# Order of the first loads, tile order in the convolution layers' first panels, and order of two vector operations in the joints

### What is the reference?

```python
def first_block(x, ...):                 # two layers
    for layer in range(2):
        f = swiglu(rms_norm(x, g[0]), ...);  x = x + 0.5 * rms_norm(f, g[1])
        h = rms_norm(x, g[2])
        m = mixer_ab(h, ...) if layer % 2 == 0 else mixer_c(h, ...)
        x = x + rms_norm(m, g[3])
        f = swiglu(rms_norm(x, g[4]), ...);  x = x + 0.5 * rms_norm(f, g[5])
    return x

def second_block(x, mem, ...):           # two layers, then a last rms_norm
    for l in range(2):
        x = x + hybrid_mixer(rms_norm_2(x, mix_norm[l]), ...)
        x = x + memory_cross_attention(rms_norm_2(x, mem_x_norm[l]), mem, ...)
        x = x + conv_gated_ffn(rms_norm_2(x, ffn_norm[l]), ...)
    return rms_norm_2(x, final_norm)

def conv_gated_ffn(h, w_up, conv_w, conv_b, w_down):
    a = h @ w_up                         # 1024 -> 2 * 2816
    a = ...                              # 3-tap convolution along the tokens
    return (silu(gate) * val) @ w_down
```

### Which lines change?

At the start, the first panel's two weight pieces are loaded behind the first two planes of X, ahead of the other six and of the constants; TensorE and VectorE no longer wait for the constants before the first panel, but TensorE right behind it and VectorE at the second phase; and ScalarE runs one square root on a constant before it waits for its first load. In the convolution layers' first panels TensorE does all eight planes of the first tile, with the norm's sums, and then the second tile, where it took both tiles plane by plane. In the joints the first plane's residual add stands right behind its product, where it stood behind the second plane's product.

```diff
@@ first_tiles
             apart = late(n)
-            pe.wait_ge(S("w_lo"), p.N + tiles)
-            for k in range(DT):
+            by_tile = early(n) and tiles > 1
+            if by_tile:
+                for i in range(tiles):
+                    feature_hi(pe, p, i, h_hi, range(DT), True, i, fresh=h_fresh(n))
+                    if i == 0:
+                        norm_add(pe, p, n, DT - 2)
+                        norm_add(pe, p, n, DT - 1)
+            else:
+                pe.wait_ge(S("w_lo"), p.N + tiles)
+            for k in () if by_tile else range(DT):
@@ post_dve
-                if k > 0:
+                if k == 0:
+                    add(0)
+                elif k > 1:
                     add(k - 1)
@@ ffn_pe
             panels(pe, g, lambda p: first_tiles(pe, p, b["norm"], 2), 0, 1)
+            if b["norm"] == 0:
+                pe.wait_ge(S("const_loaded"), 16)
@@ sync: the first loads
             for i in range(DT // 2):
                 sp.dma_start(X[:, 2 * i:2 * i + 2, :], dram["x"][:, 2 * i:2 * i + 2, :]).then_inc(S(f"x_loaded{i}"), 16)
+                if i == 0:
+                    load_pieces(sp, group(plan[0][3], "ffn", 0), lambda e, s_: dram["ffn_gu"][0, e, :, PIECE * s_:PIECE * s_ + PIECE], 0, 1)
@@ scalar
             act.wait_ge(S("eps_set"), 4)
+            nc.scalar.activation(AS[:, 0, 0:1], eps[:, 1:2], ACT.Sqrt).then_inc(S("table_ready"), 1)
+            act.wait_ge(S("table_ready"), 1)
             act.wait_ge(S("vec_loaded"), 16)
@@ vector
-            dve.wait_ge(S("const_loaded"), 16)
             split_lo(dve, 0, 0, 0)
             split_lo(dve, 1, 0, 1)
             for pos, (kind, idx, n, b) in enumerate(plan):
                 where = group(b, kind, len(GROUPS[kind]) - 1)
+                if pos == 1:
+                    dve.wait_ge(S("const_loaded"), 16)
@@ tensor
-            pe.wait_ge(S("const_loaded"), 16)
```

More of the change, by code:

```diff
@@ L199, in panels, with load_pieces @@
                 e += 1
-        def load_pieces(sp, where, src):
+        def load_pieces(sp, where, src, start=0, count=None):
             def one(p):
@@ L210, in one @@
                     sp.dma_start(d, w).then_inc(S(f"raw_loaded{p.nslot(s_)}"), 16)
-            panels(sp, where, one)
+            panels(sp, where, one, start, count)
         def split_hi(act, slot, half, m):
@@ L626, in ffn_sp @@
         def ffn_sp(sp, idx, b):
-            load_pieces(sp, group(b, "ffn", 0), lambda e, s_: dram["ffn_gu"][idx, e, :, PIECE * s_:PIECE * s_ + PIECE])
+            load_pieces(sp, group(b, "ffn", 0), lambda e, s_: dram["ffn_gu"][idx, e, :, PIECE * s_:PIECE * s_ + PIECE],
+                        int(b["norm"] == 0))
             load_pieces(sp, group(b, "ffn", 1), lambda e, s_: dram["ffn_dn"][idx, e, :, PIECE * s_:min(PIECE * s_ + PIECE, FT * 128)])
```

### What did one profiled run look like?

How to read it: one execution, slowest core, us unless ns; L and a number is a source line. 1 busy time by engine, 2 the same in 40 slices (tenths; PEclk the granted TensorE clock), 3 DMA queues, 4 the chain that set the end, 5 groups by cost and what they waited for, 6 DMA issues and landing times.

```text
span 3695.2 us, 54759 instructions
## 1 busy us (share of the span) xinstructions
PE 3520.4 (95%) x21540; PEld 2923.2 (79%) x21540; DVE 1977.4 (54%) x2724; ACT 1474.0 (40%) x2212; POOL 20.6 (1%) x38
## 2 busy tenths in 40 slices
PE   7999995799999999999999999999999998989998
PEld 6888775678887888897778888778788896778887
DVE  4442469854434443335754424856677348557753
ACT  3332432243323332335643324655444247454432
POOL 0000000000000000000000000000000000000000
PEclk9999996699999999999999999999999999999999
DMA  3223220022232223222022233012233330222232
GB/s 121 96 95 97 77 74 9 2 80 96 96 94 83 96 96 96 82 91 75 18 80 96 95 97 93 30 40 83 90 100 94 96 97 13 69 81 91 96 98 90
DMA packets 84098, 296.08 MB, mean 80 GB/s; under 512 B 9504, under 2 KB 9504, under 8 KB 83680
## 3 DMA queue, kind: packets, MB, share of 16 engines
q1 hardware_dynamic: 82512, 288.24, 24.4%
q0 software_dynamic: 1424, 5.51, 0.5%
HBM read 291.61 MB, written 2.10 MB: 79 GB/s over the span
## 4 chain that ended last, share of the span: by engine, by line
PE 87%; DVE 7%; ACT 2%; issue 2%; DMA 1%; SPq 0%; DVEq 0%; ACTq 0%
PE PS L254 22%; PE PS L245 22%; PE PS L246 22%; PE PS L343 2%; PE PS L346 2%; PE PS L344 2%; PE PS L996 2%; PE PS L1007 1%; PE PS L1020 1%; PE PS L377 1%; DVE H_LO L470 1%; DVE WK L2556 1%; DVE WLO L221 1%; ACT WHI L217 1%; PE PS L384 1%
## 5 line engine op out<-in xcount | busy, mean ns | idle before, releaser
L245 PE MATMUL PS<-WK_R,WHI 128*128 128x512 f32 (+1 forms) x3680 | 1430.6, 389 | 16.4 <-DVE WLO L221 7.5
L246 PE MATMUL PS<-WK_R,WLO 128*128 128x512 f32 (+1 forms) x3680 | 1425.0, 388 | 0.0
L221 DVE TENSOR_TENSOR WLO<-RAW,WHI 128x1024 fp32r<-128x1024 f32 x563 | 689.0, 1224 | 1203.2 <-ACT WHI L217 1200.6
L217 ACT ACTIVATE WHI<-RAW 128x1024 fp32r<-128x1024 f32 x563 | 596.0, 1059 | 997.2 <-PE PS L254 822.3
L245 PEld LDWEIGHTS PS<-WK_R,WHI 128*128 128x128 f32 x3680 | 692.5, 188 | 168.6 <-issue 23.3
L246 PEld LDWEIGHTS PS<-WK_R,WLO 128*128 128x128 f32 x3680 | 692.5, 188 | 140.7 <-issue 0.7
L254 PE MATMUL PS<-H_LO,WHI 128*128 128x512 f32 x2680 | 673.1, 391 | 4.7 <-DVE H_LO L470 4.5
L254 PEld LDWEIGHTS PS<-H_LO,WHI 128*128 128x128 f32 x2680 | 502.0, 188 | 118.3 <-DVE H_LO L470 15.9
L254 PE MATMUL PS<-HID_LO,WHI 128*128 128x512 f32 x1056 | 263.2, 389 | 0.0
L254 PEld LDWEIGHTS PS<-HID_LO,WHI 128*128 128x128 f32 x1056 | 197.9, 188 | 40.9
L1188 DVE SCALAR_TENSOR_TENSOR SC<-SC,VEC 128x511 f32<-128x511 f32 x176 | 132.2, 751 | 110.5 <-ACT SC L1155 98.6
(11 more groups left out here) (378 smaller groups left out, 3559.0 us busy)
## 6 DMA issues: line engine op xcount, KB each, us to landing
RAW<-in_ffn_gu SPq DMA_DIRECT2D x176, 512.0 KB, 3.4
RAW<-in_f_up SPq DMA_DIRECT2D x88, 512.0 KB, 3.6
RAW<-in_ffn_dn SPq DMA_DIRECT2D x64, 512.0 KB, 3.5
RAW<-in_c_in SPq DMA_DIRECT2D x32, 512.0 KB, 3.4
RAW<-in_f_dn SPq DMA_DIRECT2D x32, 512.0 KB, 3.5
RAW<-in_ffn_dn SPq DMA_DIRECT2D x32, 384.0 KB, 3.1
RAW<-in_a_in SPq DMA_DIRECT2D x22, 512.0 KB, 3.5
RAW<-in_b_out SPq DMA_DIRECT2D x16, 512.0 KB, 3.6
```

The source lines that it names most:

```text
L217: nc.scalar.activation(WHI[:, slot, :], RAW[:, slot, :], ACT.Copy).then_inc(S("w_hi"), 1)
L221: nc.vector.tensor_tensor(WLO[:, slot, :], RAW[:, slot, :], WHI[:, slot, :].bitcast(F32), ALU.subtract).then_inc(S("w_lo"), 1)
L245: pe.matmul(o, WHI[:, slot, w], hi(k), start=(first and b_ == 0), stop=False)
L246: pe.matmul(o, WLO[:, slot, w], hi(k), start=False, stop=False)
```

### What were the times without the change?

| | before |
|---|---|
| median of 3 runs | 3700.81 us (3695.28 to 3701.74) |
| profiled execution, time | 3697.01 us |
| profiled execution, span | 3695.2 us |
| TensorE matmul busy | 3520.4 us, 95% of the span |
| VectorE busy | 1977.4 us, 54% |
| ScalarE busy | 1474.0 us, 40% |
| mean granted TensorE clock | 0.977 of full speed |
| DMA, mean over the span | 80 GB/s |
| share of the chain that ended last | PE 87%, DVE 7%, ACT 2%, issue 2%, DMA 1% |

### What was predicted before the run?

The prediction took TensorE to bound the kernel, busy for 95% of the span. It summed 8 us at the start, 15 in two convolution layers and 0.5 in the joints, about 23.5 off 3700.8, to 3677 us, range 3668 to 3687.

### Did it help?

New time over old: 0.9942, so faster.

The changed kernel takes 3677.82 us (median of five, 3672.12 to 3684.08) beside 3700.81 us before (median of five, 3695.28 to 3703.41). The ratio is 0.9942, with a 95% interval of 0.993 to 0.9953: 21.5 us faster by the ratio, 23.0 by the medians. The two profiled executions have spans of 3695.2 and 3670.2 us, 25.0 us apart.

The account below looks back on a forecast made before the run.

Parts of the forecast that it names:

- 8 us at the start: Kernel start: weight pieces behind X's first two planes and an early table load bring the first matmul forward, 8 us off.
- 15 in the two convolution layers: Convolution layers' first panels: going tile by tile, TensorE goes on at once, about 7.5 us off each layer, 15 for two.
- 0.5 in the joints: Joints: the first add moves earlier, the second plane comes no sooner; 0.1 to 0.5 us each for some of six.
- 15.5 us of TensorE's work: Convolution layer's first panel: 12.5 us of matmuls plus some 3 us of sums and the spread, where it took 22.8.
- 0.26 us for a matmul: Convolution layer's first panel: each of 48 matmuls was put at 0.26 us, 12.5 us together.
- The slow clock: Convolution layers' first panels: after TensorE's stop the first dozen matmuls run slowly; no separate size was given.
- 1.4 MB: Kernel start: the data said to come ahead of the weight pieces, some 1.4 MB instead of about 4.3 MB.
- The other side: Start, convolution layers and joints: start and both layers gain nothing, each joint loses one 0.68 us operation; 3705 us.

### Why the prediction held, and where its terms were off

The prediction was 3677 us in a range of 3668 to 3687, faster with a chance of 0.93; measured are 3677.82 us and a ratio of 0.9942 (0.993 to 0.9953). It summed 8 us at the start, 15 in the two convolution layers and 0.5 in the joints. That the time came within 1 us is partly luck. Read from the two traces the three terms are 8.3, 17.0 and 0.6 us, 25.9 in all and 2.4 above the sum, while the medians stand 23.0 apart; stages that no edit touches drift by as much, and the five times of the changed kernel spread over 12 us.

**Main cause: the convolution layers' first panels.** With only that order changed the kernel took 0.996 of the time before (0.9945 to 0.9975), 14.8 us less, and each of the two layers reaches its down weights 8.3 to 9.4 us earlier (8.62 and 8.37 with the whole change). The panel used to wait for both weight pieces, though the first tile needs one. Tile by tile, the stop shrinks from 5.74 to 0.94 us at the first layer and from 5.27 to 0.51 at the second.

**The step that failed is the size of that term.** The prediction estimated 15.5 us of TensorE's work where it had taken 22.8, and so about 7.5 us for each layer (its own two figures differ by 7.3); measured in the second layer are 14.23 us against 22.63, and over the whole layers 8.4 to 8.6. Its 0.26 us for a matmul came from a group of eight low-part products, whose 2.09 us run to the end of the last one. A matmul stands in the trace with 0.39 us, but in an unbroken stream the next one starts 0.228 us behind it, and over 48 of them that is 1.5 us less. It had also not named the third saving. In the second layer the 8.40 us are 4.76 of stop, 2.39 of slow clock and 1.31 of waiting for the last low-part planes, which had stood behind the norm's reciprocal, which had stood behind sums that came late in the plane order. With the clock held up by a fill but the old order kept, the stretch behind the first twelve matmuls stayed at 12.1 us; with the new order it took 10.9. The 15 us were 17.0.

**The slow clock, argued in the prediction, is shown.** It said that the first dozen matmuls ran slowly after the stop. With the panel's wait for both pieces kept, but five constant matmuls put ahead of it, that dozen took 2.86 us instead of 5.22 at a granted clock of 1.00 instead of 0.50, and the layers reached their down weights 2.83 and 2.45 us earlier. Without such a fill the dozen took 4.3 to 5.3 us in six layers of three profiles, so the slow clock cost between 1.5 and 2.4 us, by the execution.

**The start.** It said 8 us, with a first matmul near 10.5 us; the profile has 11.38, and the first layer's down weights 8.28 us earlier. With only the start changed the ratio was 0.9983 (0.9974 to 0.9993) and the profile shows 6.74 us. The first piece was there at 7.71 and 8.39 us where 7 to 8 were said, but the second, which the first matmul also waits for, about 1.3 us behind it. The estimate had left that out: by the sizes of the transfers its 1.4 MB hold one weight piece and its 4.3 MB of before hold two; with two it is 1.9 MB. Of the 8.28 us, 7.48 are the earlier first matmul; from there to the second panel it took 0.7 us less than before, with fewer matmuls at the slow pace. The 8 us stand within what the landing varies by: over all seven profiles the down weights begin 8.0 us earlier with the new order of loads, in the mean. That the table load left the path is seen in its row, at 0.75 us instead of 13.91; it is 1.28 us long. The Trainium skill, "ScalarE: Activation LUTs", section "What ACT_TABLE_LOAD costs", gives about 1283 ns for it, and the trace agrees.

**The joints.** It said that the first plane comes sooner, the second does not, and 0.5 us come of it. With only that changed, 0.48 us came in the joint into the attention mixer and in that into the first hybrid mixer, whose first panels are laid out by tokens, and 0.12 to 0.14 us went in each joint into a feed-forward layer. That all planes behind the first come a little later, 0.12 to 0.13 us, and that this is lost in the feed-forward layers, was not in it. The 0.5 us came out at 0.6, but as a sum of gains and losses where it had put gains alone.

**The other side did not come about.** It was that TensorE stops again inside the first tile and its clock falls all the same, that the weights gain nothing in the queue they share with X, and that each joint loses an operation of 0.68 us, for 3705 us. But TensorE ran through the first tile and into the second at a granted clock of 1.00, the first piece came 6.2 us sooner, and no joint lost more than 0.14 us. Next to nothing of the saving was given back behind the panels: at the last layer's down weights the profiles stand 25.04 us apart, where start, layers and joints add up to 25.9.

### What carries over to other kernels?

Look at what the first instruction of a stage waits for, and whether it needs all of it: a panel with two tiles needs one tile's weights to begin. Price a stop of TensorE by three things, the stop, the matmuls behind it while the granted clock is low (1.5 to 2.4 us here), and what reaches the next unit late because the order was forced; and find the savings in the trace stage by stage, since a single stage that no edit touched differed by up to 4.4 us from one execution to the next (165.05 to 169.43 us). Pulling the first of several planes forward can push the later ones back: here it gained 0.48 us in two joints and lost 0.12 to 0.14 in three. That the gain needs a consumer slower than the producer of the planes fits this, but no run here tests it.

### What did the runs show of the hardware?

A matmul of 512 columns on plain floats shows as two instructions and starts 0.84 us apart from the next at a granted clock of 1.00, against 0.228 us for the rounded type that the kernel's products use. So 20 of them, put ahead of the convolution layers' first panels to fill the stop, cost 16.8 us where 4.5 were intended. The trace of before had it already: three such matmuls at the end of a joint stand there as six instructions with 2.74 us.

At the convolution layers' first panels, stops of 5.27 to 5.88 us (six layers) were followed by slow matmuls; those of 0.51 and 0.94 us in the changed kernel, and of 0.94 and 1.25 us behind a fill of five constant matmuls, were followed by matmuls at full clock. In the first mixer a stop of 2.25 us, with some 250 small matmuls (64 rows, 32 columns) just ahead of it, was followed by 11 slow ones in the kernel before and by 8 in the changed one.
